# Attention that turns its weights with a scaled diagonal and multiplies past loaded values

## The chip, the cores and the metric

The kernel runs on one core of a Trainium2 chip. The metric is the device time of one launch in microseconds; lower is better. The engines are TensorE (PE; PEld is its weight loading), VectorE (DVE), ScalarE (ACT), GpSimd (POOL) and SyncE (SP), which here only issues transfers. Each has its own queue and works it off in order; they wait for each other through semaphores.

## What is computed

One layer of a decoder: a combined projection, an mLSTM group (4 heads), a sliding-window attention group (8 heads of 64, in 2 key/value groups, window 128, with sinks), a norm for each group, one output projection, a normed residual, and a mixture of 32 experts. There are 512 prompt tokens (4 tiles of 128 rows), 8 sample tokens and 16 meta tokens, all in f32. What the change touches is this, cut:

```
def sink_softmax(s, sinks):
    m = jnp.maximum(jnp.max(s, -1), sk)
    p = jnp.exp(s - m[..., None])
    return p / (jnp.sum(p, -1) + jnp.exp(sk - m))[..., None]

def rms_norm(x, g):
    r = lax.rsqrt(jnp.mean(jnp.square(xf), -1, keepdims=True) + LN_EPS)
    return (xf * r * g.astype(F32)).astype(x.dtype)

    p = sink_softmax(s, sinks)
    o = jnp.einsum('bnhgqk,bnkhd->bnqhgd', p, vb)
...
    y = jnp.concatenate([rms_norm(hm, g_m), rms_norm(att, g_a)], axis=-1)
    return y @ w_out
...
    x <- LN(alpha * x + f(x))
```

## The kernel before

Each engine has a program written out by hand, and the order of its queue is the order of the text. The stages follow each other: input projections, mLSTM chunks and sample states; the attention loop; the output projections with norm and router; then 32 experts in turn, whose weights stream from HBM.

**The attention loop** has 8 rounds, `i = 0..7`: tile `n = i // 2`, and half of the heads (four, which share a key/value group), `half = i % 2`. On TensorE (L1174 to L1222) the order is scores(0), scores(1), turn_weights(0), scores(2), then for each i `weighted_values(i)`, `turn_weights(i + 1)`, `scores(i + 3)`. `scores` writes four heads of 128 queries by 256 keys. VectorE (L1652 to L1691) adds the bias and takes the maxima (`score_maxima`), and for each i does `denominators(i)` (sum and sink, reciprocal), `score_maxima(i + 2)`, `attended(i)`. ScalarE (L858 to L882) does `exp_scores(i + 1)` and then `turned_weights(i)`, a copy of the turned weights from PSUM to SBUF (`PTa`). `turn_weights` transposes the 8 blocks of 128 queries by 128 keys past an identity (L1198). `weighted_values` takes the turned weights as the loaded operand and moves 64 columns of values past them, two products for each head (L1209, L1210); the result has queries in its partitions. `attended` multiplies it by the reciprocal denominators and writes it into columns 512 to 1023 of `mix`, whose columns 0 to 511 hold the mLSTM result.

**Behind the loop** ScalarE waits for all eight `attended` (`at_out`), and then for each tile, the sample rows first (`TILES`), squares both halves of the row with a running sum (L890), waits for GpSimd's root (L698, L699), and scales both halves (L897, L898). TensorE transposes the tile, 8 blocks (L1233, `turn_rows`); VectorE copies it with the norm's gains as `mixT` (L1697); TensorE multiplies by the output weights (L1247 for the sample rows, L1252 for a tile), and VectorE adds the residual (L1714). From there the layer norm, its transposes (L1265), the router's product (L1276) and the choice of experts follow, interleaved with the next tile. SyncE asks for six 1 MB pieces of the first expert's weights when all `attended` are done, and for the last four when the last projection is done (L495).

## Time and profile before

| | us |
|---|---|
| median of 3 runs (1566.31 to 1573.52) | 1569.62 |
| the profiled execution, its own time | 1574.63 |
| its span | 1572.7 |
| TensorE busy | 1409.1 (90%) |
| VectorE busy | 430.1 (27%) |
| ScalarE busy | 325.4 (21%) |
| GpSimd busy | 314.1 (20%) |
| mean bandwidth from and to HBM | 295 GB/s |

The span is the time between the first and the last event of the profiled execution; its own time has 1.9 us more around it. TensorE's clock is shown as the share that was granted: 1.00 is 2.4 GHz and 0.50 is 1.2 GHz. In the fortieths of the span it stands between 0.5 and 0.7 for three slices at about a fifth of the time. TensorE's busy time holds modelled ends of pipelined products, so a stretch that is wholly busy can still be slow. A true f32 product shows as two records of the same line, a transpose as one.

### The profile page before, as it was taken

To read this page: it belongs to the slowest core of one execution; us is meant where nothing else is said; L and a number is where in the kernel's file an instruction comes from. 1 tells how busy PE (TensorE), PEld (TensorE's weight loads), DVE (VectorE), ACT (ScalarE), POOL (GpSimd) and SP (SyncE) were. 2 spreads that over 40 slices of the span, in tenths; PEclk is the share of its full clock that TensorE was granted. 3 is DMA by queue.
4 is the path that set the end of the run, shared out by engine and by line. 5 is a ranking of instruction groups with operands and counts; after the bars stand their busy time and mean duration, and the time that the engine had idled before them with its cause. 6 is when DMAs were issued, how large, how long until landed. Compare 5 with 4: busy or idle time off the path is not lost.

```text
span 1572.7 us, 32713 instructions
## 1 busy us (share of the span) xinstructions
PE 1409.1 (90%) x12980; PEld 704.7 (45%) x12980; DVE 430.1 (27%) x1005; ACT 325.4 (21%) x756; POOL 314.1 (20%) x329
## 2 busy tenths in 40 slices
PE   7999998897988999989899988899998999989981
PEld 5778876684453434323244333334333334333330
DVE  2211544433565212212132122121221112211125
ACT  1102000234000212212132221312222213222120
POOL 5222200101133121221111211112112211122002
PEclk9999997557975999999999999999999999999995
DMA  9245002304034899999999999999999999999953
GB/s 301 56 75 132 28 27 84 88 1 165 27 134 169 314 410 408 408 407 411 412 389 412 404 410 413 410 410 385 408 414 407 408 413 404 412 405 408 418 216 113
DMA packets 99747, 460.85 MB, mean 293 GB/s; under 512 B 30482, under 2 KB 39838, under 8 KB 50432
## 3 DMA queue, kind: packets, MB, share of 16 engines
q1 hardware_dynamic: 80400, 425.43, 67.0%
q0 software_dynamic: 18608, 31.19, 8.0%
q8 instruction: 109, 1.79, 0.5%
q10 hardware_dynamic: 592, 2.13, 0.3%
q14 instruction: 38, 0.31, 0.1%
HBM read 442.21 MB, written 22.37 MB: 295 GB/s over the span
## 4 chain that ended last, share of the span: by engine, by line
PE 61%; DMA 18%; DVE 10%; SPq 8%; issue 2%; ACT 1%; DVEq 0%; ACTq 0%; POOLq 0%
PE PS L1339 18%; DMA ring<-in_w_moe_dram 17%; PE PS L1361 13%; PE PS L1023 6%; PE PS L1011 6%; SPq L473 6%; PE PS L1252 4%; DVE mix L1882 2%; PE PS L1186 1%; PE PS L1352 1%; PE PS L1321 1%; SPq L481 1%; DVE qmT L1887 1%; DVE qmT L1889 1%; PE PS L1209 1%
## 5 line engine op out<-in xcount | busy, mean ns | idle before, releaser
L1339 PE MATMUL PS<-ring,mix 128*32 128x512 f32 x5376 | 607.8, 599 | 53.5 <-DMA ring<-in_w_moe_dram 42.7
L1339 PEld LDWEIGHTS PS<-ring,mix 128*32 128x32 f32 x5376 | 164.2, 110 | 456.5 <-issue 343.3
L753 POOL DMA_INDIRECT expert_rows<-mix,smalls x84 | 112.5, 1340 | 801.4 <-issue 515.2
L1882 DVE TENSOR_TENSOR mix<-PS,kn 128x512 f32<-128x512 f32 x84 | 58.0, 691 | 597.8 <-PE PS L1339 592.5
L939 ACT ACTIVATE mix<-PS,smalls 32x256 f32<-32x256 f32 x336 | 156.8, 467 | 179.2 <-PE PS L1361 176.1
L1361 PE MATMUL PS<-ring,mix 128*32 128x256 f32 x3328 | 187.0, 380 | 0.0
L1361 PEld LDWEIGHTS PS<-ring,mix 128*32 128x32 f32 x3328 | 104.7, 110 | 69.5 <-issue 0.5
L923 ACT COPY mix<-PS 128x512 f32<-128x512 f32 (+1 forms) x48 | 24.1, 535 | 471.3 <-PE PS L1331 471.3
L744 POOL DMA_INDIRECT mix<-x_rows,smalls x84 | 87.8, 1045 | 58.3 <-issue 33.4
L1023 PE MATMUL PS<-xT,ring 128*128 128x280 f32 x384 | 96.2, 413 | 0.0
L1011 PE MATMUL PS<-ring,xT 128*128 128x256 f32 (+1 forms) x400 | 94.3, 398 | 1.1 <-issue 0.9
L1023 PEld LDWEIGHTS PS<-xT,ring 128*128 128x128 f32 x384 | 75.3, 198 | 21.9 <-issue 1.9
L1011 PEld LDWEIGHTS PS<-ring,xT 128*128 128x128 f32 (+1 forms) x400 | 74.0, 187 | 21.2 <-issue 4.2
L927 ACT ACTIVATE qmT<-qmT 128x256 f32<-128x256 f32 x84 | 35.0, 417 | 139.7 <-DVE qmT L1883 139.6
L1361 PE MATMUL PS<-xT,mix 128*32 128x256 f32 x1024 | 62.7, 386 | 0.7 <-ACT mix L933 0.7
L1361 PE MATMUL PS<-X,mix 128*32 128x256 f32 x1024 | 61.7, 382 | 0.0
L1352 PE MATMUL PS<-cst,qmT 128*128 128x128 f32 x168 | 41.8, 333 | 22.2 <-DVE qmT L1889 22.0
L1252 PE MATMUL PS<-ring,qmT 128*128 128x512 f32 x128 | 60.1, 626 | 1.4 <-DVE qmT L1697 1.4
L1352 PEld LDWEIGHTS PS<-cst,qmT 128*128 128x128 f32 x168 | 26.4, 208 | 62.8 <-issue 31.7
L1833 DVE TENSOR_TENSOR smalls<-smalls 128x4 int32<-128x4 f32 (+2 forms) x32 | 5.3, 166 | 170.5 <-DMA smalls<-token_lists 168.1
L1361 PEld LDWEIGHTS PS<-X,mix 128*32 128x32 f32 x1024 | 33.6, 111 | 22.5 <-issue 1.0
L1361 PEld LDWEIGHTS PS<-xT,mix 128*32 128x32 f32 x1024 | 32.0, 111 | 22.4 <-ACT mix L933 1.2
(371 smaller groups left out, 1056.3 us busy)
## 6 DMA issues: line engine op xcount, KB each, us to landing
ring<-in_w_moe_dram SPq DMA_DIRECT2D x320, 1024.0 KB, 20.4
xT<-in_w_moe_dram SPq DMA_DIRECT2D x32, 1024.0 KB, 23.2
X<-in_w_moe_dram SPq DMA_DIRECT2D x32, 1024.0 KB, 27.0
ring<-in_w_in_dram SPq DMA_DIRECT2D x9, 1024.0 KB, 17.7
ring<-in_w_out_dram SPq DMA_DIRECT2D x4, 1024.0 KB, 10.5
X<-in_x_prompt_dram SPq DMA_DIRECT2D x4, 512.0 KB, 6.0
ring<-in_state_mlstm_C_dram POOLq DMA_DIRECT2D x1, 2048.0 KB, 16.2
ring<-in_w_in_dram SPq DMA_DIRECT2D x8, 256.0 KB, 7.7
```

The lines of the kernel that those rows point to most:

```text
L473: sp.dma_start(slot(s), w1[0, bass.ds(e, 1), P * c:P * c + P, :].rearrange("e p n -> p (e n)")).then_inc(slot_in[s], 16)
L744: nc.gpsimd.indirect_dma_start(out=xg[i], out_offset=None, in_=x1_blocks, in_offset=bass.IndirectOffsetOnAxis(ap=lists[a][:, g, 0:1].bitca ...
L753: nc.gpsimd.indirect_dma_start(out=y_dram, out_offset=bass.IndirectOffsetOnAxis(ap=lists[a][0:32, g, 1:2].bitcast(U32), axis=0), in_=ysb[g ...
L927: nc.scalar.activation(sg, gt, ACT.Sigmoid, scale=SWI).then_inc(sig_ready, 1)
L939: ins = nc.scalar.mul(ysb[g][:, 256 * t:256 * t + 256], bank(BANK0[a] + g)[32 * t:32 * t + 32, 0:256], raw[a][32 * t:32 * t + 32, g, 2:3])
L1011: ins = mm(dst[0:rows_of(b), 0:CH], xT[:, k, cols_of(b)], chunk(a % STREAM)[:, k, :], start=(k == 0), stop=(k == KT - 1))
L1023: ins = mm(dst[:, 0:HALF], chunk(c % STREAM)[:, k, P * m:P * m + P], xT[:, k, HALF * b:HALF * b + HALF], start=(k == 0), stop=(k == KT - 1))
L1252: ins = mm(bank(2 + 2 * (i % 2) + half), mixT[i % 2][:, k, :], rowpair((s0 + k // 2) % STREAM)[:, k % 2, 512 * half:512 * half + 512], sta ...
L1339: ins = mm(bank(BANK0[a] + g)[32 * t:32 * t + 32, :], xgT[XBUF[a][g]][:, P * (k % 2) + 32 * (k // 2):P * (k % 2) + 32 * (k // 2) + 32], sl ...
L1352: ins = tr(bank(6 + g % 2)[:, P * u:P * u + P], lt[g % 2][:, u::2], ident)
L1361: ins = mm(bank(BANK0[a] + g)[32 * t:32 * t + 32, 0:256], aT[g % 2][:, P * (f % 2) + 32 * (f // 2):P * (f % 2) + 32 * (f // 2) + 32], rowp ...
L1882: link(V.tensor_tensor(ht, bank(BANK0[a] + g), b1b, ALU.add))
```

## The change

The attention's result is written as features by queries. `weighted_values` loads the values (64 columns) and moves the turned weights past them, two heads (256 columns) in one product; even and odd heads go to the lower and the upper 64 partitions. `turn_weights` is no transpose any more but a true product with a diagonal that holds the reciprocal denominators: `denominators` makes that diagonal on VectorE (`scaled_id`) and signals `at_den`. `attended` multiplies by the attention gains and writes `attT`, which is used by the projection as it stands. ScalarE squares the result of each round (`squares`), and TensorE sums the squares over the features with a column of ones (`sum_squares`). The squares of the mLSTM half and all that concerns the sample rows move ahead of the loop and into its start. The mLSTM half is scaled by the ratio of the two groups' roots before it is turned; the attention group's root is multiplied in behind the projection, in the residual. GpSimd multiplies X by alpha ahead of the loop.

```diff
+        mixTs = qmT[:, :, :].rearrange("p h n -> p (h n)")[:, 2048:2048 + KT * NS].rearrange("p (k n) -> p k n", k=KT)
...
+        attT = [mix[:, n, 512:1024].rearrange("p (c q) -> p c q", c=4) for n in range(NT)]
+        sqT = [knf[:, 512 * n:512 * n + 512].rearrange("p (c q) -> p c q", c=4) for n in range(NT)]
...
+            sp.wait_ge(op_mm, 1)
             load_bias(0)
...
+            for tt in range(NT):
+                nc.gpsimd.tensor_scalar(X[:, tt, :], X[:, tt, :], ALPHA, None, ALU.mult).then_inc(x_scaled, 1)
...
+            def rms_ratios(part, t0, t1):
+                pool.wait_ge(sq_done, 2)
+                pool.wait_ge(ss_in, part + 1)
+                v, r = var2[:, t0:t1, :], rs2[:, t0:t1, :]
+                link(nc.gpsimd.tensor_scalar(v, ss2[:, t0:t1, :], 1.0 / 512, EPS, ALU.mult, ALU.add))
+                link(nc.gpsimd.tensor_tensor(r, v, powc[:, 0:1].unsqueeze(1).to_broadcast([P, t1 - t0, 2]), ALU.pow))
+                link(nc.gpsimd.tensor_tensor(ratio[:, t0:t1], v[:, :, 1], r[:, :, 1], ALU.mult))
+                nc.gpsimd.tensor_tensor(ratio[:, t0:t1], ratio[:, t0:t1], r[:, :, 0], ALU.mult).then_inc(rms_pow, 1)
...
+            def squares(i):
+                act.wait_ge(at_pv, i + 1)
+                nc.scalar.activation(sqT[i // 2][:, 2 * (i % 2):2 * (i % 2) + 2, :],
+                                     bank(4 + 2 * (i % 2))[:, 0:256].rearrange("p (c q) -> p c q", c=2), ACT.Square).then_inc(at_sq, 1)
...
+            def scale_rows(tt):
+                act.wait_ge(rms_pow, 2 if tt < NT - 1 else 3)
+                nc.scalar.mul(mix[:, tt, 0:512], mix[:, tt, 0:512], ratio[:, tt:tt + 1]).then_inc(rms_scaled, 1)
+
+            act.wait_ge(s_att, 1)
+            group_squares(NS, NT, 0)
+            group_squares(NS, NT, 1, sq_done)
             exp_scores(0)
+            for tt in range(NT):
+                group_squares(P, tt, 0, sq_done if tt == NT - 1 else None)
+            act.wait_ge(rms_pow, 1)
+            for g in range(2):
+                ins = nc.scalar.mul(mix[0:NS, NT, 512 * g:512 * g + 512], mix[0:NS, NT, 512 * g:512 * g + 512], rs2[0:NS, NT, g:g + 1])
+            ins.then_inc(rms_scaled, 1)
             for i in range(2 * NT):
                 if i + 1 < 2 * NT:
                     exp_scores(i + 1)
+                if i:
+                    squares(i - 1)
                 turned_weights(i)
-
-            act.wait_ge(at_out, 2 * NT)
-            act.wait_ge(s_att, 1)
...
             def turn_weights(i):
                 n, half = i // 2, i % 2
-                pe.wait_ge(at_exp, i + 1)
+                pe.wait_ge(at_den, i + 1)
                 if i >= 2:
                     pe.wait_ge(at_out, i - 1)
+                    pe.wait_ge(at_sq, i - 1)
                 for h in range(4 * half, 4 * half + 4):
                     for kb in range(2):
                         m = 2 * h + kb
                         w = SM if n == 0 and kb == 0 else P
-                        ins = tr(bank(4 + m // 4)[0:w, P * (m % 4):P * (m % 4) + P], Ssb[:, h, P * kb:P * kb + w], ident)
+                        ins = mm(bank(4 + m // 4)[0:w, P * (m % 4):P * (m % 4) + P], Ssb[:, h, P * kb:P * kb + w],
+                                 scaled_id[half][:, h % 4, :], start=True, stop=True)
                 ins.then_inc(at_tr, 1)
...
-                for h in range(4 * half, 4 * half + 4):
-                    v = slice(P + HD * (h // G), P + HD * (h // G) + HD)
-                    prev = kva[0:k0, NT if n == 0 else n - 1, v]
-                    dst = bank(4 + 2 * half)[:, HD * (h % 4):HD * (h % 4) + HD]
-                    mm(dst, PTa[0:k0, 2 * h, :], prev, start=True, stop=False)
-                    ins = mm(dst, PTa[:, 2 * h + 1, :], kva[:, n, v], start=False, stop=True)
+                v = slice(P + HD * half, P + HD * half + HD)
+                prev = kva[0:k0, NT if n == 0 else n - 1, v]
+                for odd in range(2):
+                    dst = bank(4 + 2 * half)[HD * odd:HD * odd + HD, 0:256]
+                    m = 8 * half + 2 * odd
+                    mm(dst, prev, PTa[0:k0, m:m + 5:4, :], start=True, stop=False)
+                    ins = mm(dst, kva[:, n, v], PTa[:, m + 1:m + 6:4, :], start=False, stop=True)
                 ins.then_inc(at_pv, 1)
...
+                for c in range(4):
+                    ins = mm(bank(3 if n < NT - 1 else 5)[:, n:n + 1], sqT[n][:, c, :], ones[:, 0:1], start=(c == 0), stop=(c == 3))
...
             for i in range(2 * NT):
+                if i == 2 * NT - 1:
+                    for n in range(NT - 1):
+                        sum_squares(n)
                 weighted_values(i)
...
-                for k in range(KT):
+                for k in range(KT if small(tt) else 4):
...
+                link(V.tensor_tensor(scaled_id[i % 2], ident.unsqueeze(1).to_broadcast([P, 4, P]),
+                                     den4[:, hs].unsqueeze(2).to_broadcast([P, 4, P]), ALU.mult), at_den)
...
                 if i + 2 < 2 * NT:
                     score_maxima(i + 2)
-                attended(i)
+                if i == 2 * NT - 1:
+                    group_sums(0, 0, NT - 1)
+                if i:
+                    attended(i - 1)
+            attended(2 * NT - 1)
+            group_sums(1, NT - 1, NT)
...
+                    link(V.tensor_tensor(mixT[i % 2], bank(0).rearrange("p (k n) -> p k n", n=P),
+                                         gcol[:, 0:4].unsqueeze(2).to_broadcast([P, 4, P]), ALU.mult), mt_cp)
...
-                link(V.scalar_tensor_tensor(z, z, ALPHA, bank(2 + 2 * (i % 2) + half), ALU.mult, ALU.add))
+                dve.wait_ge(x_scaled, tt + 1)
+                link(V.scalar_tensor_tensor(z, bank(2 + 2 * (i % 2) + half), rs2[:, tt, 1:2], z, ALU.mult, ALU.add))
```

## Rows read from the trace of the kernel before

**Rows 1.** Stages: start:end, length, busy PE PEld DVE ACT POOL, clock, DMA share, GB/s.
```profile
293.40:331.40 38.00, 37.97 (x129) 30.52 (x130) 15.57 (x35) 12.96 (x43) 0.00 (x0) 0.50 0.05 20
331.40:340.40 9.00, 9.00 (x34) 7.46 (x33) 3.71 (x8) 3.09 (x11) 0.00 (x0) 0.50 0.00 0
...
363.00:376.50 13.50, 7.31 (x80) 3.71 (x80) 2.94 (x12) 10.38 (x25) 2.72 (x6) 0.66 0.94 368
376.50:458.40 81.90, 73.86 (x242) 39.59 (x242) 44.36 (x103) 5.72 (x16) 15.63 (x24) 0.92 0.11 40
```

**Rows 2.** Chain that ended last, in the attention loop: start us, us, what.
```profile
303.67 1.71 PE PS L1198 x8
...
331.44 1.71 PE PS L1198 x8
333.15 3.71 PE PS L1186 x8
...
340.46 1.71 PE PS L1198 x8
```

**Rows 3.** Timeline of VectorE, then ScalarE, one round of the attention loop.
```profile
337.00 1.23 DVE L1666 SCALAR_TENSOR_TENSOR ring<-PS,xT 128x1024 f32<-128x1024 f32 x1 [4.61 <-PE PS L1186]
...
339.91 0.16 DVE L1670 TENSOR_TENSOR smalls<-smalls 128x4 f32<-128x4 f32 x1
340.57 0.42 DVE L1681 TENSOR_TENSOR mix<-PS,smalls 128x256 f32<-128x256 f32 x1 [0.49 <-PE PS L1210]
...
341.23 0.18 DVE L1676 RECIPROCAL smalls<-smalls 128x4 f32<-128x4 f32 x1
...
342.21 1.01 ACT L876 COPY xT<-PS 128x1024 f32<-128x1024 f32 x1
```

**Rows 4.** Chain that ended last, at the mLSTM score products.
```profile
152.34 3.57 PE PS L1057 x32
```

**Rows 5.** Timeline of GpSimd and VectorE: products elsewhere, and before the first turning.
```profile
171.14 8.96 POOL L674 TENSOR_TENSOR ring<-ring,smalls 128x512 f32<-128x512 f32 x8 [25.85 <-DVEq L1610]
...
176.19 1.01 DVE L1596 TENSOR_TENSOR ring<-ring,smalls 128x516 f32<-128x516 f32 x1
...
260.66 0.69 DVE L1596 TENSOR_TENSOR ring<-ring,smalls 128x516 f32<-128x516 f32 x1
...
294.70 0.16 DVE L1675 TENSOR_TENSOR smalls<-smalls 128x4 f32<-128x4 f32 x1
```

**Rows 6.** Chain that ended last, at the router product of the last tile.
```profile
465.85 3.64 PE PS L1276 x16
```

**Rows 7.** Timeline behind the attention loop.
```profile
363.02 0.63 ACT L890 ACTIVATE kn<-mix 8x512 f32<-8x512 f32 x1 [4.30 <-DVE mix L1681]
363.09 0.69 DVE L1702 MEMSET vaug<- 128x160 f32 x3
...
364.81 0.14 DVE L1708 TENSOR_SCALAR vaug<-vaug 1x1 f32<-1x1 f32 x1
...
368.55 0.23 DVE L1697 TENSOR_TENSOR qmT<-PS,smalls 128x64 f32<-128x64 f32 x1 [3.59 <-PE PS L1233]
...
375.23 1.22 DVE L1697 TENSOR_TENSOR qmT<-PS,smalls 128x1024 f32<-128x1024 f32 x1 [6.46 <-PE PS L1233]
```

**Rows 8.** Table of short stretches, columns as in rows 1.
```profile
432.50:437.00 4.50, 1.91 (x17) 1.67 (x15) 4.05 (x6) 0.00 (x0) 1.88 (x4) 1.00 0.00 0
437.00:440.40 3.40, 3.39 (x16) 3.40 (x17) 2.71 (x3) 0.00 (x0) 2.79 (x3) 0.50 0.03 2
668.00:676.00 8.00, 5.78 (x52) 1.22 (x44) 0.00 (x0) 0.00 (x0) 3.09 (x3) 1.00 1.02 394
758.60:762.60 4.00, 0.00 (x0) 0.00 (x0) 0.90 (x3) 3.15 (x5) 2.24 (x2) 0.84 1.01 405
...
368.80:372.20 3.40, 3.37 (x34) 1.23 (x37) 0.00 (x0) 2.21 (x6) 0.90 (x2) 0.50 1.01 426
372.20:374.00 1.80, 1.80 (x36) 0.70 (x28) 0.00 (x0) 0.26 (x1) 0.00 (x0) 1.00 1.02 432
```

More of the change, by code:

```diff
@@ L293, in decoder_layer @@
         br = xT_t[:, 4352:4384]
-        mixT = [qmT[:, :, :].rearrange("p h n -> p (h n)")[:, 1024 * i:1024 * (i + 1)].rearrange("p (k n) -> p k n", k=KT)
+        mixT = [qmT[:, :, :].rearrange("p h n -> p (h n)")[:, 512 * i:512 * (i + 1)].rearrange("p (k n) -> p k n", n=P)
                 for i in range(2)]
+        mixTs = qmT[:, :, :].rearrange("p h n -> p (h n)")[:, 2048:2048 + KT * NS].rearrange("p (k n) -> p k n", k=KT)
+        scaled_id = [qmT[:, :, :].rearrange("p h n -> p (h n)")[:, 1024 + 512 * i:1536 + 512 * i].rearrange("p (h q) -> p h q", h=4)
+                     for i in range(2)]
         lng = kmT[:, :, :].rearrange("p h n -> p (h n)")[:, 0:1024]
@@ L370, in decoder_layer @@
         powc = sml(4)
+        var2 = sml(2 * NT).rearrange("p (t g) -> p t g", g=2)
+        ratio = sml(NT)
         bst = sml(12)
@@ L411, in decoder_layer @@
         s_exp, s_sel, s_vm, s_outer, s_num = (sem(n) for n in ("s_exp", "s_sel", "s_vm", "s_outer", "s_num"))
-        s_hdone, sproj_cp, rel_in = (sem(n) for n in ("s_hdone", "sproj_cp", "rel_in"))
+        s_hdone, sproj_cp, rel_in, at_den, at_sq, ss_mm, ss_in, x_scaled = (sem(n) for n in ("s_hdone", "sproj_cp", "rel_in", "at_den", "at_sq", "ss_mm", "ss_in", "x_scaled"))
         s_max, s_aexp, s_pn = (sem(n) for n in ("s_max", "s_aexp", "s_pn"))
@@ L694, in _, with rms_small @@
                            allow_small_or_imprecise_dtypes=True).then_inc(iota_done, 1)
-            def rms_power(tt):
-                r = NS if small(tt) else P
-                pool.wait_ge(sq_done, TILES.index(tt) + 1)
-                link(nc.gpsimd.tensor_scalar(rs2[0:r, tt, :], ss2[0:r, tt, :], 1.0 / 512, EPS, ALU.mult, ALU.add))
-                nc.gpsimd.tensor_tensor(rs2[0:r, tt, :], rs2[0:r, tt, :], powc[0:r, 0:2], ALU.pow).then_inc(rms_pow, 1)
+            pool.wait_ge(unit_mm, max(unit_index("x", tt, 1) for tt in range(NT)) + 1)
+            for tt in range(NT):
+                nc.gpsimd.tensor_scalar(X[:, tt, :], X[:, tt, :], ALPHA, None, ALU.mult).then_inc(x_scaled, 1)
+            def rms_small():
+                pool.wait_ge(sq_done, 1)
+                link(nc.gpsimd.tensor_scalar(rs2[0:NS, NT, :], ss2[0:NS, NT, :], 1.0 / 512, EPS, ALU.mult, ALU.add))
+                nc.gpsimd.tensor_tensor(rs2[0:NS, NT, :], rs2[0:NS, NT, :], powc[0:NS, 0:2], ALU.pow).then_inc(rms_pow, 1)
+            def rms_ratios(part, t0, t1):
[6 more added lines that the diff above has]
+                nc.gpsimd.tensor_tensor(ratio[:, t0:t1], ratio[:, t0:t1], r[:, :, 0], ALU.mult).then_inc(rms_pow, 1)
             def norm_power(i):
@@ L722, in list_tokens @@
                         bounds_check=E * 32 * LISTG - 1, oob_is_err=False).then_inc(table_out, 16)
-            for tt in TILES:
-                rms_power(tt)
+            rms_small()
+            rms_ratios(0, 0, NT - 1)
+            rms_ratios(1, NT - 1, NT)
             pool.wait_ge(table_set, 16)
@@ L881, in _ @@
                     exp_scores(i + 1)
+                if i:
+                    squares(i - 1)
                 turned_weights(i)
-            act.wait_ge(at_out, 2 * NT)
-            act.wait_ge(s_att, 1)
-            def squares(tt):
-                r = NS if small(tt) else P
-                for g in range(2):
-                    ins = nc.scalar.activation(xsq[0:r, :], mix[0:r, tt, 512 * g:512 * g + 512], ACT.Square,
-                                               accum_out=ss2[0:r, tt, g:g + 1])
-                    link(ins) if g == 0 else link(ins, sq_done)
-            def scale_groups(tt):
-                r = NS if small(tt) else P
-                act.wait_ge(rms_pow, TILES.index(tt) + 1)
-                nc.scalar.mul(mix[0:r, tt, 0:512], mix[0:r, tt, 0:512], rs2[0:r, tt, 0:1])
-                nc.scalar.mul(mix[0:r, tt, 512:1024], mix[0:r, tt, 512:1024], rs2[0:r, tt, 1:2]).then_inc(rms_scaled, 1)
-            squares(TILES[0])
-            squares(TILES[1])
-            scale_groups(TILES[0])
-            scale_groups(TILES[1])
-            for i in range(2, NT + 1):
-                squares(TILES[i])
-                scale_groups(TILES[i])
-                if i == 2:
+            squares(2 * NT - 1)
+            for tt in range(NT):
+                scale_rows(tt)
+                if tt == 1:
                     act.wait_ge(op_mm, 1)
@@ L1222, in _ @@
                     scores(i + 3)
+            sum_squares(NT - 1)
             def turn_rows(i):
```

35 lines of the change are left out of this document (25 added, 10 removed).

## The prediction

> **What bounds the kernel now.** I read the table of stages first. Up to 363.0 us the kernel is in the attention loop. TensorE is busy without a hole in the stretches from 293.4 to 340.4, but its granted clock is 0.50, the lower of its two levels (1.2 GHz) [rows 1]. The chain of waits says the same: one round of the loop (half of the heads of one tile) takes 340.46 - 331.44 = 9.02 us, made of 8 transposes (1.71), 8 score records (3.71) and, in what is left (9.02 - 1.71 - 3.71 = 3.60), the weighted values [rows 2]. VectorE and ScalarE are busy for 3.7 and 3.1 us of such a round [rows 1] and wait for TensorE. So this stage has one price list at the low clock and another at the high one, and the change alters what TensorE streams. From 363.0 to 376.5 nothing big runs: squares, roots and scalings of whole rows stand between the last attention result and the first big projection [rows 1]. Behind 376.5 TensorE is busy again, and the expert stage from 500.4 starts off the router's results, so whatever is won or lost ahead of it moves it one for one. I found no transfer in it whose start hangs on the attention loop: the weights still missing are asked for after the last projection.
>
> **TensorE's work in a round.** The turning becomes a true f32 product with a diagonal of reciprocals. A transpose is one record; a true 128x128x128 product is two. The trace has 32 such records in 3.57 us at full clock, 0.112 each [rows 4], while the 8 transposes take 0.214 each at the low clock [rows 2], 0.107 at the high one. So 8 products are 16 records: 3.43 at low, 1.71 to 1.79 at high, instead of 1.71 at low. The weighted values go from 16 records with 64 columns moving (each held up by its 128-column weight load) to 8 records with 256 columns moving: 8 x 0.46 = 3.7 at low by the score records, which also move 256 columns (3.71/8), and 1.8 at high. At the low clock that is what they take now. The two column halves might overlap by one record (0.2 to 0.4); I take nothing for it. The scores stay: 3.71, or 1.86 at high.
>
> **A new loop of waits.** Before, a turning waited for exponentials that had been ready for a long time, and for the values written to *mix* a round earlier. Now it waits for `at_den`: VectorE must first multiply the diagonal. On VectorE's queue `denominators(i)` stands behind `score_maxima(i+1)`, which waits for the scores that TensorE issues just before `weighted_values(i-1)`. From the end of the scores: 0.14 until VectorE starts, 3.11 for the maxima (337.00 to 340.07 and the gap), 0.46 for `attended`, 0.41 for sum and reciprocal [rows 3], 0.70 for the diagonal (nearest row: a 128x516 product of two broadcast views, 0.69 [rows 5]; bounds 0.42 and 1.01, the latter with GpSimd at work), 0.08 until TensorE starts: 4.90. TensorE has only the values to do meanwhile. A round is then turning + scores + 4.90: 3.43 + 3.71 + 4.90 = **12.05 at the low clock**, 1.71 + 1.86 + 4.90 = **8.47 at the high one**, against 9.02 now. The wait is 1.5 long in the first case and 3.2 in the second. Behind the waiting turning stand the next scores, and for these waits VectorE again, so the wait is not hidden. ScalarE's added squares (0.4 by its 256-wide work) fit in its idle 5.9.
>
> **Start of the loop.** The first turning needs a diagonal: sum and reciprocal start at 294.70 [rows 5], so it starts at 294.70 + 0.41 + 0.70 + 0.08 = 295.9. At the low clock it ends at 299.3, `scores(2)` at 303.1, and turning 1 starts 0.14 + 3.11 + 0.41 + 0.70 + 0.08 later: 307.5, instead of 303.67 [rows 2]. ScalarE has two small squares while it waits anyway, and then four squares (0.82 each with the readout [rows 7]) and two scalings (about as much), 4.9 us at most, ahead of the second group of exponentials; their reader on VectorE is not due before 306, so they cost nothing. GpSimd scales X from about 284.7: four 128x1024 operations. Eight 128x512 ones took 8.96 [rows 5], so four of twice the size are at most 9, and the small rows' root follows by 294.7, before ScalarE asks for it at 296.6. VectorE's operations with two SBUF sources were slower beside GpSimd (1.01 against 0.69 [rows 5]): 0 to 1.5 on the start.
>
> **Five rounds and the end.** Turnings 1 to 5 each head a full round. High: 5 x 8.47 = 42.3, turning 6 at 349.8; then 1.71, ScalarE's copy 1.01 [rows 3] with 0.24 of hand-over, values 1.8, turning 7 1.71, the sums of squares of three tiles (12 products, 24 records bound by their weight load: 0.228 each at low by the 16 in 3.64 [rows 6], 2.7 in all at high), values 1.8, squares and `attended` 1.1: 361.9. Low: 5 x 12.05 = 60.2, then the same list at low, 21.8: 389.5. Before it is 363.0, so **-1.1 or +26.5**.
>
> **Behind the loop.** Before: 13.5 us to the first big projection. Afterwards the small rows are scaled long ago, and tile 0's ratio is there. VectorE copies the last sums (0.7), then clears and sets its tables, which were hidden (363.09 to 364.95, 1.86 [rows 7]), then turns the small rows' copy (0.48 to TensorE's start), small projection 3.5 at high (5.2 now, 3.4 of it at low [rows 8]), 4 transposes 0.5, a copy of 512 instead of 1024 columns 0.70 and a gap: 7.8, or 9.7 with the clock as it was. **-5.7 to -3.8.** In the projections the copy stands on the path between TensorE's turning and the router's product: 1.23 [rows 7] becomes 0.62, three times: **-1.8**. The residual keeps its form. The bias load behind `op_mm` has nothing queued behind it that is due earlier, and its reader is over 100 us away: 0.
>
> **The clock.** What raised it: it rose at 372.2 after 3.4 us of products over all 128 rows, though only 8 columns wide [rows 8]. What did not: 47 us of transposes, 64-row scores and 64-column values at "100% busy" [rows 1]. The new turning is a true product over all rows, and the new values stream 256 columns; so I expect a rise within the first two rounds. What lowered it: 4.0 us of idle at 758.6 and, at 437, a pause with transposes alone [rows 8]. What did not: 5.8 busy of 8 us [rows 8]. At the high clock the new pause is 3.2 long in each round, with half-array scores two steps on: between the two kinds of row. I expect it to fall two or three times in the five rounds. A fall costs 1.7 (a turning at low) to 3.6 (its scores too).
> The Trainium skill, "TensorE: Matmul & The Clock Gate", Part 4 on the PE-mode transpose, says that transposing doesn't engage the full clock. The 0.50 of the loop agrees with that, and by this rule alone the change would have the high price list.
> The same page, in Terms, calls transpose mode four times faster for f32. That speaks against the change; what it would do here is the fourth case below, and the true products' 0.112 a record are against it.
>
> **The cases.**
> 1. *High and held*: -1.1 - 5.7 - 1.8 = -8.6; with the rise already in the first turning or scores up to 2 more, -10.6; with overlapping halves -13. Chance 0.30.
> 2. *Rises, falls two or three times*: -8.6, up to -2 for an early rise, and 2.2 falls x 1.7 to 3.6 = +3.7 to +8. Middle about **-4.5**, from -8 to +5. Chance 0.44, the likeliest.
> 3. *Stays low* (slower): the loop's new wait replaces TensorE's full queue at 12.05 a round; +26.5 - 3.8 - 1.8 = **+20.9**. Between the two prices (8.47 a round for -8.6, 12.05 for +20.9) the sign turns at an average round of about 9.5. For it: scores cover 64 rows only, a third of the time; against: the rise at 372.2. Chance 0.20, with half-way forms from +8 on.
> 4. *A true product costs four transposes*: 3.4 instead of 1.7 a turning at high, 8 turnings: +13.6 on case 1, +5. Chance 0.03; rest 0.03.
> That the change would do nothing is excluded: the record counts change.
>
> **The numbers.** The sum stands against the profiled execution, 1574.63 (span 1572.7 and 1.9 around it): 1570.1. The median of the runs is 1569.62, 5.0 lower, so I give 1565.1. Range: low end case 1 with its extras, 1557; high end into case 3, 1587, leaving out some 0.17 above and little below. A measurement of this kernel tells about 0.5% (7.8 us) from no change. Faster by more: nearly all of case 1 (0.27) and some of 2 (0.08): 0.35. Slower by more: case 3 (0.18), bits of 2 and 4: 0.22. Within: 0.43. The likeliest case's own range is 1561 to 1575.
>
> **What would show it.** Clock column of the loop: near 1.00 in case 1, 0.7 to 0.9 in case 2, 0.50 in case 3. Starts of the turnings 8.5 apart at high, 12 at low, each released by VectorE's diagonal, not by ScalarE. 16 records in a turning in 1.7 to 3.4 us. Last `attended` to first big projection 7.8 to 9.7. Wrong if VectorE's chain is not what releases the turning, if the diagonal takes well over 0.7, or if the projections change by more than 2.

## The result and the profile after

The changed kernel takes **1585.66 us** (median of 4 runs, 1584.86 to 1589.82) against 1571.57 for the kernel before on the same chip (4 runs, 1566.31 to 1574.06): ratio 1.0092, 95% interval 1.0070 to 1.0114. It is 14 us slower. The time lies in the forecast range, but the forecast was 1565.1, on the other side of the kernel before. The profiled execution took 1585.42 (span 1583.5).

The table of stages, columns as in [rows 1]:

```profile
294.10:307.50 13.40, 13.22 (x32) 6.59 (x32) 3.97 (x8) 5.32 (x18) 0.00 (x0) 0.50 0.00 0
307.50:321.40 13.90, 13.23 (x32) 6.59 (x32) 4.38 (x10) 3.93 (x15) 0.00 (x0) 0.50 0.00 0
...
331.80:342.10 10.30, 6.44 (x32) 5.23 (x33) 4.39 (x9) 3.47 (x12) 0.00 (x0) 0.83 0.00 0
...
375.95:386.30 10.35, 7.92 (x83) 4.52 (x83) 2.56 (x13) 2.44 (x6) 1.28 (x4) 0.68 0.88 347
386.30:468.00 81.70, 74.15 (x230) 38.74 (x230) 42.92 (x101) 2.55 (x9) 15.78 (x20) 0.90 0.14 56
```

Where TensorE was busy without a hole at the low clock [rows 1], there are now two kinds of round: the first two full and still at 0.50, the later ones only 6.44 of 10.30 us busy, at a mean of 0.83. The chain that ended last (start us, us, what) shows the turnings' starts and one round (short steps cut):

```profile
294.10 5.34 PE PS L1224 x16
299.44 3.72 PE PS L1211 x8
...
307.56 5.35 PE PS L1224 x16
...
321.48 3.55 PE PS L1224 x16
...
331.82 3.50 PE PS L1224 x16
335.32 1.94 PE PS L1211 x8
...
337.38 1.23 DVE ring L1710
...
338.63 1.23 DVE smalls L1711
...
340.08 0.18 DVE smalls L1713
...
340.49 0.44 DVE mix L1728
...
341.14 0.19 DVE smalls L1720
341.36 0.70 DVE qmT L1721
...
342.10 3.48 PE PS L1224 x16
```

Against [rows 2]: the chain no longer stays on TensorE. It leaves it after the scores (337.26), goes through VectorE's maxima (L1710, L1711), the attended result (L1728), the reciprocal and the diagonal (L1721), and comes back at 342.10, 4.84 us later. A turning takes 5.34 in the first two rounds, those of tile 0, and 3.5 in the later ones up to the seventh turning. Both run at the low clock, the 3.5 for all but their last few records, so the difference is not the clock's: in tile 0 every other block is only 48 columns wide (`w = SM`), and there the 16 records take longer. Behind the loop, against [rows 7], the timeline shows:

```profile
377.71 0.69 DVE L1760 MEMSET vaug<- 128x160 f32 x3
...
379.61 0.23 DVE L1752 TENSOR_TENSOR qmT<-PS,smalls 128x64 f32<-128x64 f32 x1
...
379.89 4.99 PE L1291 MATMUL PS<-ring,qmT 128*8 128x256 f32 x64 [1.59 <-DVE qmT L1752]
...
385.57 0.69 DVE L1755 TENSOR_TENSOR qmT<-PS,smalls 128x512 f32<-128x512 f32 x1 [5.74 <-PE PS L1275]
```

**The account.** The stages of the two profiled executions, in us:

| Stage | Before | After | Difference |
|---|---|---|---|
| up to the first scores (not touched) | 283.85 | 280.73 | -3.1 |
| first scores to first turning | 9.58 | 13.37 | +3.8 |
| turning 0 to turning 1 | 10.24 | 13.46 | +3.2 |
| turning 1 to turning 2 | 9.73 | 13.92 | +4.2 |
| turning 2 to turning 5, three rounds | 27.06 | 30.89 | +3.8 |
| turning 5 to the last attended result | 22.52 | 23.58 | +1.1 |
| last attended result to first big projection | 13.5 | 10.37 | -3.2 |
| whole loop, first scores to first big projection | 92.66 | 105.59 | +12.9 |
| projections and router, to the first expert product | 123.89 | 123.91 | 0.0 |
| experts | 1072.3 | 1073.3 | +1.0 |

12.9 + 0.0 + 1.0 = 13.9, close to the 14.1 between the medians; the start, 3.1 earlier by chance, is why the two spans differ by 10.8 only. So the loss is in the attention loop, and more of it in the first two rounds (+7.4) and the start (+3.8) than in the three rounds behind them (+3.8). "Loop" below is always that stretch, first scores to first big projection; it can be compared between executions whose beginnings differ.

### The profile page after: what moved, and what is told of

Same layout as the page of the kernel before. It is cut to its first block, busy times and chain, and to the rows that moved or that the text cites. A ratio compares the mean times of both kernels' runs of the same rounds, so it can differ in the third digit from the quotient of the medians.

```text
span 1583.5 us, 32758 instructions
## 1 busy us (share of the span) xinstructions
PE 1403.5 (89%) x12996; PEld 694.6 (44%) x12996; DVE 435.8 (28%) x1015; ACT 322.6 (20%) x752; POOL 326.4 (21%) x333
## 3 DMA queue, kind: packets, MB, share of 16 engines
q8 instruction: 109, 1.79, 0.5%
## 4 chain that ended last, share of the span: by engine, by line
PE 60%; DMA 18%; DVE 11%; SPq 7%; issue 3%; ACT 0%; DVEq 0%; ACTq 0%; POOLq 0%
PE PS L1383 19%; DMA ring<-in_w_moe_dram 17%; PE PS L1405 13%; PE PS L1048 6%; PE PS L1036 6%; SPq L480 5%; PE PS L1296 4%; PE PS L1224 2%; DVE mix L1941 2%; PE PS L1396 1%; PE PS L1365 1%; SPq L488 1%; DVE qmT L1946 1%; DVE qmT L1948 1%; PE PS L1211 1%
## 5 line engine op out<-in xcount | busy, mean ns | idle before, releaser
L1383 PEld LDWEIGHTS PS<-ring,mix 128*32 128x32 f32 x5376 | 168.4, 110 | 451.2 <-issue 345.2
L1405 PEld LDWEIGHTS PS<-ring,mix 128*32 128x32 f32 x3328 | 104.6, 110 | 69.6 <-issue 0.3
L1224 PE MATMUL PS<-qmT,ring 128*128 128x128 f32 (+1 forms) x128 | 30.2, 407 | 23.2 <-DVE qmT L1721 23.2
```

The source lines that it names most:

```text
L1224: ins = mm(bank(4 + m // 4)[0:w, P * (m % 4):P * (m % 4) + P], Ssb[:, h, P * kb:P * kb + w], scaled_id[half][:, h % 4, :], start=True, sto ...
L1383: ins = mm(bank(BANK0[a] + g)[32 * t:32 * t + 32, :], xgT[XBUF[a][g]][:, P * (k % 2) + 32 * (k // 2):P * (k % 2) + 32 * (k // 2) + 32], sl ...
L1405: ins = mm(bank(BANK0[a] + g)[32 * t:32 * t + 32, 0:256], aT[g % 2][:, P * (f % 2) + 32 * (f // 2):P * (f % 2) + 32 * (f // 2) + 32], rowp ...
```

## Experiments

Two theories stood at the start. **Waits**: the loss is VectorE's order, which puts a pause into each round and lets the clock fall in it. **Price**: the loss is what a true f32 product costs TensorE against a transpose, whatever waits for it. A third joined later, the **clock at the start**: the first two rounds run at the low clock, and the rest follows.

| Kernel | Median (runs) | Ratio to before, 95% | Loop |
|---|---|---|---|
| before | 1570.2 to 1572.1 | 1 | 92.66 |
| after | 1585.66 (4) | 1.0092 [1.0070, 1.0114] | 105.59 |
| e1_diag_ahead | 1580.53 (7) | 1.0056 [1.0036, 1.0076] | 102.15 |
| e2_result_ahead | 1573.70 (10) | 1.0009 [0.9996, 1.0023] | 93.35 |
| e3_filler | 1579.23 (6) | 1.0050 [1.0030, 1.0070] | 97.20 |
| e4_diag_twice | 1596.54 (1) | | 115.64 |
| e5_transposes | 1583.07 (1) | | 101.32 |
| e6_x_early | 1584.65 (1) | | 105.80 |
| e7_all | 1568.08 (10) | 0.9984 [0.9967, 1.0000] | 90.39 |
| e8_before_products | 1572.42 (10) | 1.0003 [0.9987, 1.0019] | 91.69 |
| e9_warm_start | 1559.38 (4) | 0.9918 [0.9888, 0.9947] | 79.71 |
| e10_warm_rounds | 1568.15 (10) | 0.9976 [0.9957, 0.9995] | 80.63 |
| e11_before_warm | 1570.20 (10) | 0.9988 [0.9973, 1.0003] | 92.23 |
| e12_warm_start_again | 1559.93 (6) | 0.9919 [0.9896, 0.9942] | 79.80 |
| e13_after_warm | 1581.72 (6) | 1.0067 [1.0043, 1.0090] | 101.43 |

### Is VectorE's chain on the path

**e4_diag_twice** makes the diagonal a second time in each round.

```diff
+                link(V.tensor_tensor(scaled_id[i % 2], ident.unsqueeze(1).to_broadcast([P, 4, P]),
+                                     den4[:, hs].unsqueeze(2).to_broadcast([P, 4, P]), ALU.mult))
                 link(V.tensor_tensor(scaled_id[i % 2], ident.unsqueeze(1).to_broadcast([P, 4, P]),
                                      den4[:, hs].unsqueeze(2).to_broadcast([P, 4, P]), ALU.mult), at_den)
```

> The changed kernel with the multiplication that makes the diagonal done twice (0.7 more in each round on VectorE, the same result). Theory W: it lies on the loop that sets the round, so each of the rounds is 0.7 longer, 10.3 to 11.0, and the time 5 to 6 longer: about 1591. Theory P: VectorE is idle half of the time, the round stays at 10.3 and the time at 1586.

TensorE's idle time ahead of a turning grew from 3.85 to 4.57, which is the 0.70 of the added multiplication. Eight of them are 5.6 at most, but the loop grew by 10.05. One later round, for one, ran its scores at the low clock too (turnings at 346.81 and 359.89, 13.1 apart). So the chain is on the path, and in this run the longer pause cost more than its own length.

**e1_diag_ahead** moves the denominators of the next round ahead of the maxima in VectorE's order, **e2_result_ahead** the attended result too.

```diff
+            denominators(0)
             for i in range(2 * NT):
-                denominators(i)
+                if i + 1 < 2 * NT:
+                    denominators(i + 1)
                 if i + 2 < 2 * NT:
                     score_maxima(i + 2)
...
                 if i:
                     attended(i - 1)
```

In e2 `score_maxima(i + 2)` stands behind `attended(i - 1)`.

> The changed kernel with one edit on VectorE's queue: the diagonal of round i+1 is made ahead of the maxima of round i+2, not behind them. Theory W (the new loop of waits sets the round and its pause lets the clock fall): the turning then waits only for the attended result, which still stands behind the maxima: 0.14 + 3.11 + 0.46 + 0.08 = 3.8 instead of 4.84 from the end of the scores; if the clock holds in the shorter pause, a round is 1.98 + 1.94 + 3.8 = 7.7 instead of 10.3, five rounds and the start give -14: about 1571. Theory P (the turning by true products is dear by itself, 3.5 a round or more, whatever waits): 3.5 + 1.94 + 3.8 = 9.2 a round, -5: about 1580.

> As the one before, and the attended result too goes ahead of the maxima, so that the turning waits for nothing that hangs on the scores just issued. Theory W: no pause to speak of, the clock stays high, and a round is VectorE's and ScalarE's own cycle, maxima 3.1 + exponentials 2.3 + diagonal 1.1 + result 0.5 = 7.0 (TensorE 5.8): about -20 on the changed kernel, 1565. Theory P: TensorE is full at the low clock, 5.35 + 3.72 + 4.2 = 13.3 a round, +15: about 1600.

e1 alone recovered 5 of the 14 us, and a pause stayed. VectorE's timeline (start, us, then what) and TensorE's chain of e1 in one round show why:

```profile
332.68 1.22 DVE L1710 SCALAR_TENSOR_TENSOR ring<-PS,xT 128x1024 f32<-128x1024 f32 x1 [2.85 <-PE PS L1211]
...
335.79 0.42 DVE L1728 TENSOR_TENSOR mix<-PS,smalls 128x256 f32<-128x256 f32 x1
```

```profile
333.57 2.75 issue
336.32 0.68 PE PS L1224 x4
```

The diagonal is long made, but the turning of a round also waits for the attended result of two rounds earlier (its PSUM banks), and that is still queued behind the maxima: it ends at 336.21, the turning starts at 336.32. The expectation on the side of the price theory had 1580 for e1, which is what came out; it was right by number and not by cause, as e2 shows. With both moved, TensorE's timeline is

```profile
335.27 2.05 PE L1224 MATMUL PS<-qmT,ring 128*128 128x128 f32 x16
337.25 1.99 PE L1211 MATMUL PS<-kaT,ring 64*128 64x256 f32 x8
341.23 0.66 PE L1237 MATMUL PS<-xT,kva 128*64 128x256 f32 x4 [1.99 <-ACT xT L897]
341.71 0.61 PE L1238 MATMUL PS<-xT,kva 128*64 128x256 f32 x4
342.25 2.05 PE L1224 MATMUL PS<-qmT,ring 128*128 128x128 f32 x16
```

The turning follows the values without a gap, the only pause left is ScalarE's copy (1.99), a round is 6.98 long instead of 10.3, and the clock holds for three turnings in a row before it falls at the next (349.23, 3.38 us). The median fell by 12 of the 14 us, the loop by 12.2. The products of the price theory are all still there. It expected 1600 here, so it does not explain the 14 us by itself. But the waits theory's 1565 was missed by 9 as well: the first two rounds still take 12.1 and 13.6 against 10.24 and 9.73 before, and the later ones (6.7 to 7.0 against 9.02) only pay for that.

### What the products cost, and what raises the clock

**e5_transposes** puts the transposes back and leaves all else, waits included, as in the changed kernel. The diagonal is made and not used, so the denominators are left out of what is computed.

```diff
-                        ins = mm(bank(4 + m // 4)[0:w, P * (m % 4):P * (m % 4) + P], Ssb[:, h, P * kb:P * kb + w],
-                                 scaled_id[half][:, h % 4, :], start=True, stop=True)
+                        ins = tr(bank(4 + m // 4)[0:w, P * (m % 4):P * (m % 4) + P], Ssb[:, h, P * kb:P * kb + w], ident)
```

**e8_before_products** is the reverse: the kernel before with its transposes written as true products with the identity.

```diff
-                        ins = tr(bank(4 + m // 4)[0:w, P * (m % 4):P * (m % 4) + P], Ssb[:, h, P * kb:P * kb + w], ident)
+                        ins = mm(bank(4 + m // 4)[0:w, P * (m % 4):P * (m % 4) + P], Ssb[:, h, P * kb:P * kb + w], ident,
+                                 start=True, stop=True)
```

> The changed kernel with its turning done by transposes as before, behind the same wait for the diagonal, which is made and not used (so the denominators are left out of the attention's result). Theory C: without the true products the granted clock stays at 0.50 in the whole loop; a turning is 1.71, and a round 1.71 + 3.72 + 4.84 = 10.3: the first two rounds 3.4 shorter each than in the changed kernel, the others alike, about 1579. Rival (the new form of the values alone, or the scores, raise the clock): it rises in the loop, rounds 8 to 9, about 1572.

> The kernel before with one edit: its turning is a true product past the plain identity instead of a transpose; waits and everything else stay. Theory W: without a new wait TensorE has no pause, the true products raise the clock, and a round falls from 9.0 to 6 to 7: -14 to -20 on the kernel before, about 1555. Theory P: the clock stays low and a round is 5.35 + 3.71 + 3.6 = 12.7: +26, about 1597.

The tables of stages, columns as in [rows 1]; first e5, then e8:

```profile
300.00:310.00 10.00, 9.76 (x26) 4.96 (x25) 3.98 (x8) 3.72 (x13) 0.00 (x0) 0.50 0.00 0
...
340.00:350.00 10.00, 7.04 (x24) 4.47 (x23) 4.40 (x9) 3.16 (x11) 0.00 (x0) 0.50 0.00 0
```

```profile
300.00:310.00 10.00, 10.00 (x31) 6.75 (x32) 3.12 (x8) 2.95 (x11) 0.00 (x0) 0.50 0.00 0
310.00:320.00 10.00, 10.00 (x37) 8.27 (x37) 3.71 (x8) 2.45 (x10) 0.00 (x0) 0.50 0.01 2
320.00:330.00 10.00, 9.32 (x61) 7.90 (x60) 5.21 (x10) 4.08 (x11) 0.00 (x0) 0.97 0.00 1
```

With transposes the clock stays at 0.50 through the whole loop; the new form of the values (256 columns from 64-column weights) does not raise it. With true products it rises in both kernels, but only in the third round, near 320. The waits theory's pause is there in e5 too (2.96 idle ahead of each turning), and its later rounds of 10.5 at the low clock are hardly longer than the changed kernel's 10.3: what the products win there by the clock they lose by their own length. The first two rounds differ: 10.0 and 10.5 in e5, 13.5 and 13.9 in the changed kernel. They gain 6.9 for e5, and what lies behind them gives back 2.6, so that its loop is 4.3 shorter with all waits in place. Its one run took 2.6 less than the changed kernel, where 7 was expected. The first two rounds, those of tile 0, run at the low clock with transposes and with true products alike. e8's chain gives the price:

```profile
290.21 5.35 PE PS L1198 x16
...
303.91 5.28 PE PS L1198 x16
```

16 records in 5.35 are 0.334 each at the low clock, and 8 transposes had taken 1.90 and 1.71: about +3.5 a turning. That is the price in tile 0 alone. Where all blocks are 128 columns wide, a turning that ran wholly at the low clock took 3.65 until the scores began, +1.9 on the transposes' 1.71; e11 (below) has one. Its timeline, and the row of its table of stages around it:

```profile
310.05 3.73 PE L1198 MATMUL PS<-cst,ring 128*128 128x128 f32 x16
313.70 3.78 PE L1186 MATMUL PS<-kaT,ring 64*128 64x256 f32 x8
```

```profile
310.00:320.00 10.00, 10.00 (x38) 8.56 (x38) 3.12 (x5) 2.36 (x8) 0.00 (x0) 0.50 0.00 1
```

In e8 the first two rounds last 13.6 and 13.2 instead of 10.24 and 9.7, the later ones 6.4 to 7.4 instead of 9.02; the two cancel (loop 91.69 against 92.66, ratio 1.0003). Neither expectation (1555 and 1597) came out. So the price is real, but it outweighs what the clock gives back only in the two rounds of tile 0.

### The pause or the clock

**e3_filler** fills the pause: three products of the identity with a 512-column constant behind the values of rounds 0 to 5, their result unused. **e13_after_warm** puts five such products between the scores of round 1 and the first turning, where TensorE waits 6.9 us anyway, and nothing elsewhere.

```diff
                 weighted_values(i)
+                if i < 2 * NT - 2:
+                    for _ in range(3):
+                        mm(bank(5 + 2 * (i % 2)), ident, cst.rearrange("p i n -> p (i n)"), start=True, stop=True)
```

```diff
             scores(1)
+            for _ in range(5):
+                mm(bank(7), ident, cst.rearrange("p i n -> p (i n)"), start=True, stop=True)
             turn_weights(0)
```

> The changed kernel with three idle f32 products (128 rows, 512 columns moving, result not used) on TensorE behind the weighted values of each of the first six rounds, where TensorE pauses for the diagonal. They take 2.65 at the high clock, less than the pause. Theory C (the pause lets the clock fall, and the fall makes the turning 3.5 instead of 2.0): the clock stays near 1.00 once it has risen, a round is 1.98 + 1.94 + 4.84 = 8.8 instead of 10.3, -7.5 over five rounds; the first two, where the products run at the low clock (5.3 each time), lose up to 5 and win an earlier rise: 1578 to 1583. Rival (the turning takes 3.5 for another reason, such as operands that clash with VectorE's or ScalarE's work): rounds stay at 10.3 or longer, 1586 to 1595.

> The changed kernel as it is, with five idle products (128 rows, 512 columns, result unused) between the scores of round 1 and the first turning, and nothing else. It tells whether the clock or the chain of waits costs the changed kernel its 14 us. If the clock of the first rounds were the cause: TensorE is at full clock from the first turning, rounds of 8.8 to 9 us, and the time falls by some 12 us or more, to 1571 to 1574. If the chain is the cause and the clock follows from its pauses: the first turning comes a little later, at most the first one or two rounds gain 3 us each, the clock falls in each pause again, rounds of 10.3 come back, and the time is 1578 to 1584.

In e3 the clock is 1.00 from 320 to 360 and a round is 8.84 (2.05 turning, 1.94 scores, 4.84 wait): this is the changed kernel's round without the clock's fall, 1.4 shorter than its 10.3. The loop is 8.4 shorter, in spite of one round of 17.4 in which the fillers run at the low clock. The chain of waits thus costs most of a round even at full clock: e2's is 6.98. e13's chain is

```profile
295.02 3.14 PE PS L1224 x16
298.16 1.94 PE PS L1211 x8
...
304.49 5.35 PE PS L1224 x16
309.84 3.72 PE PS L1211 x8
...
318.41 3.47 PE PS L1224 x16
...
328.67 3.46 PE PS L1224 x16
```

The first turning and its scores run at full clock (3.14 and 1.94), the first round gains 4 us, and behind a pause of only 2.1 the clock is at 0.50 again: the second turning takes 5.35 and its round 13.9, then come rounds of 10.3. The median is 3.9 below the changed kernel's, though the intervals of the two ratios overlap, and this trace is the slowest of the six runs (1586.03): its loop is 4.2 shorter, its expert stage 3.9 longer. The low clock at the start is therefore not by itself the cause of the 14 us. The order of VectorE's queue, with the pauses that it makes, is: that edit alone (e2) brings back 12. The same order with a first round at the high clock leaves some 10 (ratio 1.0067).

### The start, and a version that beats both

**e6_x_early** moves GpSimd's scaling of X by ALPHA to where the sample state's work starts, some 100 us earlier.

```diff
+            for tt in range(NT):
+                nc.gpsimd.tensor_scalar(X[:, tt, :], X[:, tt, :], ALPHA, None, ALU.mult).then_inc(x_scaled, 1)
             pool.wait_ge(unit_mm, max(chunk_units(c) for c in range(len(CHUNKS))))
...
-            for tt in range(NT):
-                nc.gpsimd.tensor_scalar(X[:, tt, :], X[:, tt, :], ALPHA, None, ALU.mult).then_inc(x_scaled, 1)
```

> The changed kernel with GpSimd's scaling of X moved from the start of the loop (11.0 us there) to behind its work on the sample states, some 100 us earlier. If it is what delays VectorE's first maxima: the first turning starts 1 to 2 us earlier counted from the first scores (13.4 now, 9.6 before), and the time falls by as much unless it now slows VectorE in the mLSTM stage. If the delay is ScalarE's and the diagonal's alone, nothing moves.

First scores to first turning went from 13.37 to 12.01, since VectorE's small operations beside GpSimd shrank (in the changed kernel two of them take 0.95 and 0.75 where they take 0.17 and 0.16 otherwise, 1.4 in all). But the loop did not get shorter (105.80): the 1.4 was given back in the rounds. It has one run.

**e7_all** is e2 with e6's move and with VectorE's setting of the tables put into the last round, ahead of the group sums.

```diff
                 if i == 2 * NT - 1:
+                    set_tables()
                     group_sums(0, 0, NT - 1)
```

> The changed kernel with diagonal and attended result ahead of the maxima (as in the run e2_result_ahead, 1573.7), X scaled early, and VectorE's clearing of its tables moved from behind the loop (1.9 us ahead of the small projection) into the wait of the last round. If these are independent: 1573.7 - 1 to 2 - 1.9 = about 1570, no different from the kernel before (1571.9). If the clock's rise alone decides, it scatters around 1573.

Its loop is 3.0 shorter than e2's: 1.4 of it at the start, and the rest is about what the tables took there (1.9). The first two rounds still cost 12.1 and 13.6. **e9_warm_start** adds e13's five products to e7, and **e12_warm_start_again** is the same kernel once more. **e10_warm_rounds** adds one more idle product to each of the rounds 0 to 5. **e11_before_warm** is e8 with four such products, to see whether the kernel before with true products gains as much.

> The run e7_all with five idle f32 products (128 rows, 512 columns moving) on TensorE between the second scores and the first turning, where it pauses 5.5 us. Theory C (the first two rounds are slow because nothing in them raises the clock): the clock rises before the first turning, which then takes 2.0 instead of 5.35, and the rounds 0 and 1 take 7 to 9 instead of 13; the products themselves delay the first turning by 1 to 3: about 1568 - 8 = 1560. Rival (the first rounds are bound by VectorE and ScalarE, or the clock falls back at once because these rounds have half-filled products): no gain, 1568 to 1571.

> As e9_warm_start, with one more such idle product behind the weighted values of each of the first six rounds (0.9 at the high clock), against the falls of the clock inside the loop. Theory C: the clock stays at 1.00 from the first rise to the end of the loop, rounds 7.0 throughout, 2 to 4 less than e9_warm_start. Rival: VectorE's and ScalarE's cycle of 7.0 already binds and the idle product only lengthens TensorE's part: the same or up to 3 more.

> The kernel before with its turning as true products past the identity (as e8_before_products, 1572.4), and four idle products ahead of the first turning. Theory C: the two first rounds, 13.5 each there at the low clock, fall to 7 or 8, less 4 for the idle products that now stand in TensorE's way: about 1564, well below the kernel before. Rival (the weighted values with 64 columns moving let the clock fall again): 1572 to 1578.

> The same kernel as e9_warm_start, run a second time because the first had four runs only and because e10_warm_rounds, with one idle product a round more, came out 9 us slower with a loop of the same length. If the gain is the loop's (clock at full from the first turning on, 7 to 9 us less than e7_all before the loop's end), the time is 1558 to 1562 again, ratio to before 0.990 to 0.994. If a part of the 12 us came from how the experts' weights happened to arrive in that call, it comes out at 1563 to 1568, like e10_warm_rounds.

TensorE's timeline of e9, its first rounds and one later turning:

```profile
288.90 5.89 PE L1251 MATMUL PS<-cst 128*128 128x512 f32 x10
294.73 3.14 PE L1222 MATMUL PS<-qmT,ring 128*48 128x128 f32 x16
297.80 1.99 PE L1209 MATMUL PS<-kaT,ring 64*128 64x256 f32 x8
...
308.95 2.05 PE L1222 MATMUL PS<-qmT,ring 128*128 128x128 f32 x16
```

From turning 0 to turning 2 it takes 14.2 us instead of e7's 25.7, and the later rounds are as long as e7's (34.3 from turning 2 to turning 7 in both). The products at the start cost next to nothing (12.23 from the first scores to the first turning, e7 12.01), because they lie in a wait. The second set of runs gave the same: 1559.93, ratio 0.9919. So **e9 is 11 to 13 us faster than the kernel before and 26 faster than the changed one**. Against e7, the same kernel without the five products, it gains 10.7 in the loop and 8.7 in the median.

e10's loop is 0.9 longer than e9's, so the products in the rounds bring nothing once the order is right. But e10 is 9 us slower in its median, and 7.7 of that is in its profiled execution's expert stage (485.61 to 1567.0, against 484.65 to 1558.3), where no edit is. The waits there for weights are alike (38.4 against 38.9); "issue" has 18.1 against 13.2. What makes it is open; neither expectation allowed for it.

In e11 the clock is 0.91 from 290 to 300 and 0.50 again from 300 to 320, with TensorE busy throughout:

```profile
290.00:300.00 10.00, 10.00 (x50) 6.98 (x48) 3.71 (x8) 3.91 (x15) 0.00 (x0) 0.91 0.03 13
300.00:310.00 10.00, 10.00 (x31) 7.27 (x31) 2.94 (x5) 2.08 (x8) 0.00 (x0) 0.50 0.01 2
```

In e9 at the same place it stays at 1.00. The two differ there in the form of the values (64 columns moving against 256), in the number of idle products (four against five), and in VectorE's and ScalarE's work beside them. The new form of the values may be what holds the clock; neither was tried alone. e11's loop is no shorter than e8's (92.23 against 91.69), and its time lies between what the two sides of the expectation gave.

## Why the prediction was wrong, step by step

The forecast was case 2: a sum 4.5 below before, of which +3.0 for the loop up to the last attended result, -5.7 behind it and -1.8 in the projections. Measured: +16.1, -3.2 and 0.0, and +1.0 in the experts.

1. **The new loop of waits: right.** 4.90 from the end of the scores to the turning was predicted, 4.84 came, with the same links in the same order; the diagonal took 0.70. The full-clock round of 8.47 is 8.84 in e3. The values took 1.0 at the high clock and not 1.8; this leaves the round as long as it was, but it makes the pause 3.85 instead of the 3.2 that the forecast of the clock used.
2. **The clock: the step that failed.** The rise was put within the first two rounds, and two to three falls among the rest. It rose after 321, in the third round, so rounds 0 and 1 ran whole at 0.50 (13.46 and 13.92 against 11.6 and 8.47 of the sum): +7.3. The late rise is 4.0 of that: in e3 the same round 1, with the same wait, ran at the high clock and took 9.96. The rest is step 3. Then the clock fell in each of four pauses, not in two or three. The stretches of one pause show it, columns as in [rows 1]:

```profile
335.30:337.30 2.00, 2.00 (x11) 1.50 (x12) 0.00 (x0) 1.01 (x1) 0.00 (x0) 1.00 0.00 0
337.30:338.30 1.00, 0.96 (x8) 0.37 (x8) 0.92 (x1) 0.00 (x0) 0.00 (x0) 1.00 0.00 0
338.30:342.10 3.80, 0.00 (x0) 0.00 (x1) 3.47 (x9) 1.61 (x7) 0.00 (x0) 0.95 0.00 0
342.10:343.40 1.30, 1.30 (x6) 1.30 (x7) 0.00 (x0) 0.82 (x4) 0.00 (x0) 0.50 0.00 0
343.40:345.60 2.20, 2.20 (x13) 2.08 (x12) 0.00 (x0) 0.00 (x0) 0.00 (x0) 0.61 0.00 0
```

   A fall costs 1.5 (3.5 for a turning instead of 1.98), below the 1.7 to 3.6 allowed. Rounds 2 to 5 took 10.25 to 10.34 against 8.47: +7.3, of which four falls are 5.8 and the longer full-clock round 1.5. The middle of the forecast had +4 or so for falls and early rise together, and its 3.7 to 8 for falls alone holds the 5.8. [rows 8] held one fall after 4.0 us of idle and one pause without, and the forecast's pause of 3.2 was placed between them; it belonged with the first. e1's pauses of 2.75 cost the clock too (its granted clock is 0.50 from 337.4 to 350), so the 3.2 would hardly have kept it.
3. **The price of a true product: right for whole blocks, mis-sized for tile 0.** I took twice the 0.112 of [rows 4], or 0.214 by the transposes' own low-clock figure [rows 2], 3.43 a turning. For blocks of 128 columns that came: 3.65 at the low clock (e11), 1.98 at the high one, where 1.71 to 1.79 was the forecast. In tile 0, where blocks of 48 and 128 columns take turns, the 16 records take 5.35 at the low clock and 3.14 at the high one (e9 and e13), and the sum had no term for that. It is 1.9 in round 0, and 1.4 would have been left in round 1 even with the clock up: the other 3.3 of step 2's +7.3. Why such blocks cost more is open.
   The Trainium skill, "TensorE: Matmul & The Clock Gate", in Terms, calls transpose mode four times faster for f32. The runs show less: in tile 0 5.35 against 1.71 at the low clock, 3.1 times; for whole blocks 3.65 against 1.71, 2.1 times, and at the high clock 1.98 against 1.04 (eight transposes in the kernel before at 390.34), 1.9 times. The fourth case's 3.4 a turning at the high clock was near for the two turnings of tile 0 (3.14) and far off for the other six.
4. **The start: 1.3 short.** 12.05 from the first scores to the first turning was predicted, 13.37 came. GpSimd's four operations took longer than the "at most 9" from [rows 5], and one operation of VectorE beside them took 0.95:

```profile
281.66 11.02 POOL L705 TENSOR_SCALAR X<-X 128x1024 f32<-128x1024 f32 x4
...
291.76 0.95 DVE L1713 TENSOR_SCALAR smalls<-smalls 128x4 f32<-128x4 f32 x1
```

   The prediction had put 0 to 1.5 for just that and took 0; e6 shows 1.4 for it.
5. **Behind the loop: -3.2 instead of -5.7 to -3.8.** The tables (1.9) and the copy (0.70) came as put down. The small projection took 4.99 and not 3.5, since more than half of it ran at the low clock; the case's sum had taken the full-clock end. The last round, turning 6 to the last attended result, took 13.33 and not 12.1 for the same reason.
6. **The projections: 0.0 instead of -1.8.** The copy was 0.70 instead of 1.22, three times, as said. But behind a pause that the kernel before has as well (1.83 here, 1.88 there) the clock fell this time: the router's 16 records took 1.02 and not 0.63, and the products behind them were slower too. e2, e9 and e12 show what the step was worth: 122.4 for the stage, where before and most others had 123.9.
7. **The rival of case 3** (a round longer than 9.5 on average turns the sign) was the right rule. Rounds 1 to 5 took (362.62 - 307.56) / 5 = 11.0 on average, by the price line between 8.47 (-8.6) and 12.05 (+20.9) a sum of +12. Its picture, a clock at 0.50 throughout, was not what happened, but its mechanism was: the wait that takes the place of a full queue. It was given 0.20, because I let the rise at 372.2 [rows 8] stand for a rise anywhere.

Case 1's sum was -8.6. Above it lie the start 1.3, tile 0's products 3.3, the late rise 4.0, the longer full-clock round 1.5, the four falls 5.8, the last round 1.2, the stretch behind the loop 2.5, the projections 1.8 and the experts 1.0: 22.4 in all, which makes -8.6 into 13.8, and 13.9 was measured. The forecast had allowed some 4 of them. That the time still fell inside the range owes to the range's high end, which was drawn for case 3.

The Trainium skill, "TensorE: Matmul & The Clock Gate", Part 4 on the PE-mode transpose, says that a PE-mode transpose doesn't engage the full clock. e5 bears this out, 0.50 for the whole loop. What I drew from it, that true products would bring the high price list, was only half so: in the rounds of tile 0, where half of the blocks have 48 rows or columns, the same instruction ran at 0.50 for 27 us.

## What to carry to other kernels

When a TensorE operation starts to wait for another engine's result, write down that engine's queue between the two, all of its waits, and move everything that the next TensorE step needs ahead of what the step after needs; here that was worth 12 of the 14 us that the change had lost. Price TensorE work from a row of the same block shape at the same clock, odd-sized blocks by themselves, and count a repeated pause as a repeated fall until a row shows otherwise. Where TensorE waits anyway, idle products in that wait can pay (10.7 us of the loop in e9). They gave 4.2 where the rounds behind have a long pause (e13) and nothing in the kernel before (e11), so try them on the kernel at hand.

## What the runs showed that I had not expected

- Eight true f32 products whose blocks are by turns 48 and 128 columns wide cost more than eight whole ones: 5.35 against 3.65 at the low clock, 3.14 against 1.98 at the high one. Transposes of the same blocks do not show it (1.90 and 1.71 in tile 0, 1.71 later). From the high clock to the low one, turnings of either kind lengthen 1.7 to 1.8 times, the scores (0.243 and 0.465 a record) 1.9, eight transposes (1.04 and 1.71) 1.6.
- True products at "100% busy" did not raise the clock in tile 0's rounds: 0.50 from 294 to 321 in the changed kernel and from 290 to 320 in e8. Five products of 128 rows and 512 columns ahead of them did (0.92 in 290 to 300 in e9).
- In an unbroken stretch of work the raised clock fell again in e11, whose values move 64 columns, and held in e9, whose values move 256. Other things differed too, the number of idle products ahead among them (four and five), so what decides is not shown.
- Four GpSimd operations of 128x1024 took 11.02, 2.76 each, and a 128x4 operation of VectorE beside them 0.95 instead of 0.17.
